# Turning the decayed keys token-major by a transposing DMA instead of by TensorE, with the next head's forget product ahead of both score products

**Profile.** The page is one execution under the profiler, slowest core; times in us unless marked ns, Lnnn a source line. Parts: engine busy times, 40 slices in busy tenths (PEclk is TensorE's granted clock), DMA queues, the critical chain, the costliest instruction groups (busy, mean ns, idle before and its releaser), DMA issues.

```text
span 3514.2 us, 49212 instructions; the slowest of 8 cores (3490.8 to 3514.2 us)
## 1 busy us (share of the span) xinstructions
PE 3428.0 (98%) x17356; PEld 1597.3 (45%) x17356; DVE 2188.3 (62%) x3808; ACT 1049.0 (30%) x1702; POOL 279.8 (8%) x533
## 2 busy tenths in 40 slices
PE   6799999999999999999999999999999999999998
PEld 2344444444444444444444444444444444444446
DVE  1577876876766756658487564454476575664746
ACT  3135644111242121121264454411124101112026
POOL 2200010111000000000010000000000000000000
PEclk8899999999999999999999999999999999999999
DMA  9965476996936555655487424355383454454553
GB/s 191 155 100 95 85 120 105 155 163 108 204 60 122 101 109 92 113 107 93 74 193 157 73 50 73 69 94 88 62 203 63 81 91 92 79 91 86 95 93 112
DMA packets 108402, 377.47 MB, mean 107 GB/s; under 512 B 11393, under 2 KB 31361, under 8 KB 91777
## 3 DMA queue, kind: packets, MB, share of 16 engines
q0 software_dynamic: 76176, 314.97, 52.2%
q1 hardware_dynamic: 31986, 59.36, 5.7%
HBM read 672.44 MB, written 16.78 MB: 196 GB/s over the span
## 4 chain that ended last, share of the span: by engine, by line
PE 85%; DMA 6%; DVE 4%; ACT 2%; issue 2%; SPq 0%; DVEq 0%; ACTq 0%; POOL 0%; POOLq 0%
PE PS L657 53%; PE PS L645 26%; PE PS L830 3%; DVE SB L1649 2%; DMA SB<-w_ada_c 2%; DMA SB<-xT 1%; DMA SB<-w_in_l 1%; DMA SB<-w_ada_l 1%; DVE SB L1662 1%; DVE SB L1643 1%; ACT L1285 0%; PE PS L883 0%; PE PS L1182 0%; ACT SB L1220 0%; SPq L547 0%
## 5 line engine op out<-in xcount | busy, mean ns | idle before, releaser
L657 PE MATMUL PS<-SB 128*128 128x512 bf16 x8624 | 1868.2, 379 | 1.3 <-DVE SB L1643 1.1
L657 PEld LDWEIGHTS PS<-SB 128*128 128x128 bf16 x8624 | 842.7, 98 | 1021.7 <-issue 24.0
L645 PE MATMUL PS<-SB 128*128 128x512 bf16 (+2 forms) x5440 | 1171.8, 373 | 10.1 <-DVE SB L1888 5.3
L645 PEld LDWEIGHTS PS<-SB 128*128 128x128 bf16 x5440 | 522.5, 99 | 611.6 <-issue 44.1
L1643 DVE TENSOR_TENSOR SB<-PS,SB 128x512 f32<-128x512 f32 (+2 forms) x532 | 358.2, 675 | 639.5 <-PE PS L657 525.6
L1643 DVE TENSOR_TENSOR SB<-SB 128x512 bf16<-128x512 f32 (+6 forms) x772 | 448.1, 601 | 88.1 <-ACT SB L1478 20.3
L1649 DVE SCALAR_TENSOR_TENSOR SB<-PS,SB 128x512 f32<-128x512 f32 (+3 forms) x512 | 360.9, 713 | 178.9 <-PE PS L657 88.8
L1646 DVE TENSOR_TENSOR SB<-SB 128x512 bf16<-128x512 bf16 (+3 forms) x901 | 461.0, 542 | 16.6 <-PE PS L657 5.5
L1426 ACT ACTIVATE PS<-PS 128x512 f32<-128x512 f32 x166 | 96.6, 582 | 871.6 <-PE PS L657 871.6
L1649 DVE SCALAR_TENSOR_TENSOR SB<-SB,PS 128x128 f32<-128x128 f32 (+3 forms) x452 | 209.5, 465 | 230.4 <-PE PS L645 115.9
L830 PE MATMUL PS<-SB 128*128 128x512 bf16 x1024 | 227.1, 381 | 2.5 <-DMA SB<-w_v_l 2.3
(11 more groups left out here) (117 smaller groups left out, 1539.5 us busy)
## 6 DMA issues: line engine op xcount, KB each, us to landing
SB<-w_fi_l POOLq DMA_DIRECT2D x88, 1024.0 KB, 8.6
SB<-w_fp_l POOLq DMA_DIRECT2D x48, 768.0 KB, 7.3
SB<-w_in_l POOLq DMA_DIRECT2D x70, 512.0 KB, 7.3
SB<-xT SPq DMA_DIRECT2D x64, 512.0 KB, 13.9
SB<-w_ada_l POOLq DMA_DIRECT2D x64, 512.0 KB, 7.9
SB<-w_m_l POOLq DMA_DIRECT2D x32, 1024.0 KB, 11.0
SB<-w_ada_c POOLq DMA_DIRECT2D x32, 512.0 KB, 33.4
SB<-w_v_l POOLq DMA_DIRECT2D x32, 512.0 KB, 6.7
```

Of the source, the lines that this page charges most:

```text
L645: ins = e.matmul(p, w[i], rhs[i], start=(i == 0), stop=(i == n - 1))
L657: ins = e.matmul(p, w[:, i * 128:i * 128 + 128], rhs[i], start=(first and i == 0), stop=(i == n - 1), skip_group_check=not first)
```

**Old kernel.**

| what | value |
|---|---|
| time, three runs | 4152.94, 4068.63, 3515.81 us (median 4068.63) |
| the profiled execution's own time | 3515.34 us |
| its span, slowest core | 3514.2 us |
| spans of the 8 cores | 3490.8 to 3514.2 us |
| TensorE matmul busy | 3428.0 us (98%) |
| VectorE busy | 2188.3 us (62%) |
| ScalarE busy | 1049.0 us (30%) |
| chain that ended last | PE 85%, DMA 6%, DVE 4%, ACT 2%, issue 2% |
| DMA queues, share of 16 engines | GpSimd's 52.2%, SyncE's 5.7% |

**Reference program.**

```
b      = cumsum(log f)                           # per chunk
o      = (q*exp(b)) @ state + mask(q~ @ k~^T) @ v # out, scores
k_dec  = k * exp(b_last - b)                     # "decayed keys"
state  = exp(b_last)*state + k_dec^T @ v         # contraction over tokens
```

**Modification.** TensorE's turn and ScalarE's copy are gone. SyncE issues for each half of each head one transposing DMA from B1 to B5, once VectorE has written that half, and `kv` of a half waits for its own DMA. The writer of B1 two heads later waits for the DMA of that half instead of the turn. In `begin_tail` the forget product of the next head, where there is one, moves ahead of the scores of half 0. The first turn of stage 1 is issued between the output stores of the two halves of stage 0.

```diff
@@ sp_program
+    def turn(s, n):
+        i = n % 3
+        for hf in range(2):
+            if n >= 3:
+                sp.wait_ge(*k.mm.at(f"{s}kv.{n - 3}.1"))
+            elif s:
+                sp.wait_ge(*k.ol[n % 2][n // 2].at(f"{s - 1}out{n % 2}.{n // 2}"))
+                sp.wait_ge(*k.mm.at(f"{s - 1}kv.{9 + n}.1"))
+            sp.wait_ge(*k.vec.at(f"{s}kdec.{n}.{hf}"))
+            e.dma_start_transpose(out=H(k.B5[i], hf).rearrange("p (b r) -> p b r", r=128),
+                                  in_=H(k.B1[n % 2], hf)).then_inc(*k.tl[i][hf](f"{s}tr.{n}.{hf}"))
     for s in range(NST):
+        for n in range(s, 12):
+            if n == 5:
+                ...  # the load of wgk2 with its waits, until now ahead of everything in the stage
+            turn(s, n)
...
             for hf in range(2):
+                if hf:
+                    turn(s + 1, 0)
                 for fc in ENDING:
...
@@ pe_program: turn() is gone
@@ def kv
-        pe.wait_ge(*act.at(f"{s}B5.{n}"))
+        pe.wait_ge(*k.tl[n % 3][hf].at(f"{s}tr.{n}.{hf}"))
@@ def begin_tail
-        turn(s, n)
-        scores(s, n, 0)
         if between:
             between()
+        scores(s, n, 0)
         scores(s, n, 1)
@@ act_program: copy_B5() and its calls are gone
@@ vec_program, def keys
-            q.wait_ge(*mm.at(f"{s}tr.{n - 2}"))
+            q.wait_ge(*k.tl[(n - 2) % 3][hf].at(f"{s}tr.{n - 2}.{hf}"))
```

More of the change, by code:

```diff
@@ L146, in __init__ @@
         self.al = [self.counter(f"modulation{i}", 16) for i in range(8)]
+        self.tl = [[self.counter(f"turned{i}_{h}", 16) for h in range(2)] for i in range(3)]
         self.hl = [self.counter(f"early{i}", 16) for i in range(12)]
@@ L547, in sp_program @@
         e.dma_start(out=k.xall[i], in_=k.xT[i, :, 0:ST]).then_inc(*k.xl[i](f"x0.{i}"))
+    def turn(s, n):
[9 more added lines that the diff above has]
+                                  in_=H(k.B1[n % 2], hf)).then_inc(*k.tl[i][hf](f"{s}tr.{n}.{hf}"))
     for s in range(NST):
         tok = s * ST
[L550 to L555, removed]
+        for n in range(s, 12):
+            if n == 5:
+                if s == 0:
+                    sp.wait_ge(*k.act.at("0tanh.3.1"))
+                    sp.wait_ge(*k.vec.at("mu6"))
+                else:
+                    sp.wait_ge(*k.vec.at("fin0.1.15"))
+                e.dma_start(out=k.wgk2, in_=k.wgk2_d[:, :]).then_inc(*k.cl[4](f"wgk2{s}"))
+            turn(s, n)
         for i in range(16):
@@ L843, in v_of @@
         return gi, k.v[gi % 2], (n % 4) * 128 if n < 8 else (n % 2) * 256
[L845 to L853, removed]
     def scores(s, n, hf):
@@ L1293, in silu_g @@
         e.activation(out=H(k.B4[name], hf), in_=p, func=AF.Silu).then_inc(*act(f"{s}silu.g{n}.{ec}.{hf}"))
[L1295 to L1303, removed]
     def state(s, n, g):
@@ L1401, in heads @@
                 last_squares(s, 8, 16)
-            early_B5 = v_first(s, n) or A and n not in V_AT[s]
-            if early_B5:
-                copy_B5(s, n)
             silu_g(s, n, 0)
@@ L1408, in heads @@
                 last_root(s, 1)
-            if not early_B5:
-                copy_B5(s, n)
             if n < 7:
```

**Outcome.** About level: a run takes 0.34% more time than it did.

The changed kernel took 3530.67 us (median), the kernel before 3516.49 us in the same set of runs; the ratio is 1.0034, with a 95% interval of 1.0024 to 1.0044. That is about 12 us slower, small but clear of noise. Forecast were 3508 us, about 7 us faster.

What follows compares the result with a forecast made beforehand. TensorE was taken to bound the kernel in the heads; 3515 us less 14 for turns and pauses plus 7 for waits on the transposing DMA gave 3508 us, with a range of 3490 to 3600 us.

Steps and rivals of the forecast that it cites:

- TensorE bounds the heads: In the heads: TensorE is busy nearly all the time, so removed work gains time only while nothing makes it wait.
- the outcome stays within 2%: Whole kernel: a time within 2% of the kernel before, held likely at 0.79.
- A gain of 14 us: In the heads: TensorE's removed turns and half of its pauses before the scores together save about 14 us.
- 10 from the turns: On TensorE: 24 turns of eight transposes go, about 0.43 us of issue each, 10 us in all.
- 4 from pauses: In 16 of 24 heads: half of TensorE's pauses of some 0.4 us between turn and scores come back, 4 us.
- the likeliest case: Between decayed keys and kv: a transposing DMA takes 6 to 8 us from wake-up to landing.
- seven short heads: At kv: about seven heads with little free time wait 1 us each on each pass, some 7 us lost.
- the free time: From keys written to kv start: 6.2 us in head 7, some 0.7 less without the turn; 10.7 us in head 6.
- The other side: Second half lands 15 us after its keys, queued; 16 heads stall 5 to 8 us, about 3620 us; over 2% slower: 0.20.

**Why the prediction was wrong.**

The main cause of the measured outcome: in head 7 of stage 0 the transposing DMA of the second half was in flight together with weight loads, needed 15 to 19 us instead of 2.7, and the kv product waited 8.8 to 11.0 us for it on every core. With that one head turned by TensorE again, the slowest of a die's four cores took 3503.7 us on average, against 3507.8 in the kernel before, where the changed kernel takes 9 to 12 us more than before.

- *TensorE bounds the heads, and the outcome stays within 2%.* Right: 1.0034. The chance of 0.79 was on it.
- *A gain of 14 us, 10 from the turns and 4 from pauses.* Too large by more than half: with the three waiting heads back on TensorE the whole gain was about 6 us. The time from kv to kv fell by 0.44 us per head in heads 8 to 11 of stage 1, where nothing else bound them, and by up to 0.9 us in the heads where the forget product went ahead of the scores. It did not fall at all in the five heads without such a product in the tail (heads 1, 3, 4 and 7 of stage 0, head 7 of stage 1): there the scores wait for VectorE's queries, the turn stood inside that wait, and its 0.44 us became a longer pause (0.87 us instead of 0.43 in most of them, 2.2 instead of 1.4 in head 7 of stage 0). With the DMAs in and the old order kept, the heads with a forget product gained nothing either. The pause itself was there in 12 heads before, not in 16: heads 9 and 11 had none in either stage.
- *Most of the gain, 10 of 14 us, is the turn's.* The reordering alone, with the turn kept on TensorE, gave 3.8 us (3504.0 +-1.1 against 3507.8 +-1.3). I counted it as a part of the 4 us of pauses; it was the larger part of the 6 us that could be had.
- *The transposing DMA takes 6 to 8 us in the likeliest case, so seven short heads wait 1 us each.* This is the step that failed. The median was a little lower (5.7 us). The trace before has less than 9 us between keys and kv in four heads only, not seven (heads 1, 3, 4 and 7 of stage 0), and in three of them the DMAs landed in 2.5 to 5.4 us in the profiled core and kv waited for none. I took the latency from a plain load of the same bytes, which goes in about 144 packets, 128 of them of 1 KB, where a transposing DMA has 544. And I used one latency for all heads, and what counts is the longest one against the free time of its own head: 2.4 to 18.5 us over 48 DMAs. I read the free time of head 7's first half alone; its second half, the one that waited, had 5.4 us, the shortest of all. The rows that I read showed the free time (6.2 us in head 7) and not what else the DMA engines had to do then. The trace of the kernel before showed that too (its rows stand below the list): GpSimd issues six loads of 512 KB between 412 and 420 us, and the last of them landed at 433 us. Instead of 7 us lost in small waits there were about 14 us in heads 6 and 7 of stage 0 and 3.6 us in head 1 of stage 1 (mean over the cores), idle TensorE at half clock included.
- *The other side: the second half lands 15 us after its keys, queued behind weights.* The size and the mechanism were named and came true, 16.5 us in the profiled core; but I gave it to all 16 heads at 5 to 8 us each and 3620 us (the one head waited 8.8 to 11.0), and never to the few heads where a slow DMA outlasts the free time. A case between was missing, and the sum tipped from -7 to +12 us.

GpSimd's loads at head 7 of stage 0 in the kernel before, each of 512 KB (start us, us, engine line op):

```profile
411.90 0.53 POOL L367 DMA_DIRECT2D SB<-w_v_l  x1 [21.90 <-PE PS L915]
413.62 1.06 POOL L367 DMA_DIRECT2D SB<-w_v_l  x2 [1.19 <-issue]
418.18 1.05 POOL L400 DMA_DIRECT2D SB<-w_ada_l  x2 [3.50 <-DVE SB L1649]
419.22 0.55 POOL L367 DMA_DIRECT2D SB<-w_in_l  x1
```

In head 1 of stage 1 the neighbours are others: the output stores of stage 0 were still landing until 1909.6 us in the profiled core, on the same queue ahead of the transposing DMAs, with weights beside them. Four of eight cores waited 5.7 to 10.4 us there, four not at all. That these stores and weights made the DMA late there was not tested by a run of its own. Turned by TensorE, this head and head 6 of stage 0 no longer waited; how much each brings by itself was not separated.

Holding the weights back until the DMAs of head 7 of stage 0 had landed shows that the loads made them late, as the DMAs then landed in 3.6 and 4.4 us; but the value product of head 8 then waited 4.2 us for weights, and the kernel only drew level (3509.7 +-3.1 against 3507.8 +-1.3).

**What to carry to other kernels.**

Before a step of the critical path is moved to a DMA, lay the timeline of the loads in flight beside every single slack, and price the transfer there by its packets: with another queue busy, each of its packets waited here for one of the neighbour's, so packets of 256 bytes lost against packets of 4 KB, however few bytes they carried. Work that an engine does while it would wait anyhow is worth nothing when removed; look at the pause behind it first, and try a reordering alone.

**What was unexpected of the hardware.**

- A transposing DMA of 128x512 bf16 (128 KB) between SBUF places went in 544 packets, 512 of them of 256 bytes and 18 to 31 ns each. With few or no weight packets beside it, it landed in as little as 2.4 us (a plain 128 KB load of x took 2.2 us at the fastest); beside weight packets of 4 KB (322 ns each) it took 15 to 19 us in the worst head, as both queues got packets in equal number (456 against 457 in 9 us).
- The load that shared the engines was hardly slower for it: the weights issued at 420.5 us landed after 9.7 us, against 10.2 us for the like load in the kernel before.
- SyncE was busy 1.21 us with the issue of a transposing DMA (median; 1.17 to 4.77), against 0.33 us for a plain store.
